# Folding the query norm into the softmax and moving attention steps up in a two-layer hybrid trunk

## Chip, core and metric

The kernel runs on one core of a Trainium2 chip as one launch. The metric is the device time of the whole launch in microseconds, of which the median of several runs is taken. TensorE multiplies matrices, VectorE, ScalarE and GpSimd work elementwise, and SyncE issues the loads.

## What is computed

The reference is a two-layer encoder trunk over 272 tokens: 16 learned meta tokens and 256 frames in chunks of 64, each of 1024 features. Each layer normalises its input, projects it by `w_in`, runs three mixers side by side, projects their outputs by `w_out`, and then applies a PEER block (product-key experts over 16384 experts). Only the attention mixer is touched by the change:

```
q = _rms(z[..., :ATTN_Q].reshape(B, L, KV_HEADS, Q_PER_KV, HEAD_DIM), q_norm_g)
k = _rms(z[..., ATTN_Q:ATTN_Q + ATTN_KV].reshape(B, L, KV_HEADS, HEAD_DIM), k_norm_g)
...
s = jnp.einsum('bcqgrd,bckgd->bcgrqk', q, k).astype(jnp.float32) * (HEAD_DIM ** -0.5)
s = s - slopes[None, :, :, None, None] * dist[:, None, None]
...
m = jnp.maximum(jnp.max(s, axis=-1, keepdims=True), sk)
p = jnp.exp(s - m)
p = p / (jnp.sum(p, axis=-1, keepdims=True) + jnp.exp(sk - m))
```

There are 8 query heads and 2 key heads of 64 features. `_rms` divides by the root of the mean square and multiplies by a learned gain. The other mixers are RWKV-7 (a recurrence over chunks of 64, with a triangular inverse in each chunk) and a convolution of 31 taps with a layer norm.

## The kernel before, in words

Activations lie feature-major: 128 features on the partitions and up to 272 tokens on the free axis. `w_in` is projected in 18 tiles of 128 columns (`NZ`), in the order RWKV, convolution, queries (tiles 12 to 15, `ZQ`), keys (16, `ZK`), values (17, `ZV`). Each weight is split into a high part (`high`, line 627, a cast on ScalarE) and a low part (`low`, line 544, a subtraction on GpSimd), and each tile is three matrix products per 128 features. `evacuate` on ScalarE copies a finished tile from PSUM to `z`, after the `high` of the tile three places ahead. GpSimd runs the lows of tiles up to 20 first, then the gating product (line 556) and the convolution (taps at line 560, sums at 569).

RWKV follows on TensorE, VectorE and ScalarE: transposes to token-major, the gram matrices of five chunks with a mask on VectorE (line 1511), then five *levels* that build the triangular inverse by doubling (`product` on TensorE, a copy on ScalarE at line 769, updates on VectorE at lines 1538 and 1541), then the *recurrence* over chunks (line 1553), the means and variances of its output (lines 1574 to 1599), and the convolution's layer norm, whose mean on TensorE waits for `s_conv`.

Attention runs in between. Each of the three engines has a generator `attention(l)` whose body is cut by `yield` into steps, and `after(steps)` at fixed places of the RWKV program runs one step. There are five places in each level: one behind the first products and four behind the updates. What is left when the places are used up runs in a loop `for _ in steps`, on TensorE behind the mean and both variances. A wait in a step holds everything behind it on its engine. The queries form three tiles: 16 meta tokens (layer 0 only), tokens 16 to 143 (144 keys), and tokens 144 to 271 (208 keys). Each tile takes two halves of four heads. Its steps are: scores of one half, of the other half, with the distance added on VectorE at line 1423, the maximum (1430 to 1433), eight exponentials on ScalarE (681), the normalisation of all heads in one product (1439), and then for each half transposes (966), copies (692), products with the values, and a copy into `cat` (698).

Ahead of the first tile stands the norm of queries and keys: squares on VectorE (1503), sums over features on TensorE by a product with a block of ones, a root on ScalarE (602), three reciprocals (1393) and five products with gains (1396) on VectorE, copies of keys and values without tokens 16 to 79 (1399 and 1400), the transposes of the values (935) and their copies (1406).

Before `w_out`, TensorE waits until VectorE has written the RWKV part of `cat`, runs 14 warming products on zeros (`warm`, 28 records) and then the projection. The scales are added and the distances applied as follows:

```
ins = v.scalar_tensor_tensor(pr[:, hh, :], dist, -SLOPES[hh] * HD ** 0.5,
                             ps[0:nq, 1 + c // 2, (c % 2) * nk:(c % 2 + 1) * nk],
                             ALU.mult, ALU.add)
...
nc.scalar.activation(pr[:, hh, :], pr[:, hh, :], ACT.Exp, bias=small[0:nq, 1, hh:hh + 1],
                     scale=HD ** -0.5, accum_out=small[0:nq, 2, hh:hh + 1])
```

## Time and profile before

| | |
|---|---|
| runs, us | 2120.01, 2122.08, 2127.78 |
| median, us | 2122.08 |
| span of the profiled execution, us | 2125.6 |
| mean granted TensorE clock over the span | 0.961 |
| busy share: TensorE, VectorE, GpSimd, ScalarE | 93%, 69%, 61%, 45% |

The profile shows one execution; its span runs from the first to the last instruction, and what lies around the span isn't shown. Busy shares are means over stages with different limits, so they say little of one stage. The mixers of layer 0 lie between about 60 and 233 us of the span, those of layer 1 between about 1120 and 1297 us; the rest is mostly the two PEER blocks. In a timeline, a row gives start, length, engine, line, operation, shapes and count of a merged group, and in brackets the idle time of the engine just before it and what ended it.

### The profile page before, as it was taken

The numbers are of one execution on the slowest core, as the hardware profiler recorded it, in microseconds if no ns is written. First come the engines' busy times: TensorE is split into PE (matmuls) and PEld (weight loads), VectorE is DVE, ScalarE is ACT, GpSimd is POOL, SyncE is SP. The second block draws the span as 40 slices with busy tenths as digits, with TensorE's granted clock in tenths as the row PEclk, the third lists the DMA queues.
The fourth block names the chain that finished last, engine by engine and source line by source line (L and its number), as shares of the span: only waits on it lengthen the run. The fifth ranks groups of instructions, "written<-read, shape, count | busy, mean of one in ns | idle before, by whom it ended". The sixth has DMA issues, their size and how long they took to land.

```text
span 2125.6 us, 43559 instructions
## 1 busy us (share of the span) xinstructions
PE 1976.9 (93%) x16496; PEld 1888.4 (89%) x16496; DVE 1458.0 (69%) x2763; ACT 963.9 (45%) x1645; POOL 1289.0 (61%) x667
## 2 busy tenths in 40 slices
PE   6857899999999999999998577999999999999999
PEld 6855899999999999999988466999999999999998
DVE  2773419994777788788757634199727777887886
ACT  5512446554333354555554124465543333555553
POOL 3798377998666633233047983789986666332430
PEclk9977899999999999999999679999999999999999
DMA  4400255565444598888743002555654445998995
GB/s 159 124 2 1 80 169 159 179 196 169 147 145 145 152 353 313 289 308 320 241 144 110 1 1 80 179 168 182 185 187 136 145 147 192 347 326 300 311 344 154
DMA packets 106236, 387.48 MB, mean 182 GB/s; under 512 B 11792, under 2 KB 12048, under 8 KB 105744
## 3 DMA queue, kind: packets, MB, share of 16 engines
q1 hardware_dynamic: 87696, 318.93, 45.8%
q0 software_dynamic: 18432, 67.12, 8.6%
q8 instruction: 67, 1.10, 0.2%
q14 instruction: 41, 0.34, 0.1%
HBM read 384.95 MB, written 1.05 MB: 182 GB/s over the span
## 4 chain that ended last, share of the span: by engine, by line
PE 60%; POOL 24%; issue 13%; DVE 1%; ACT 1%; DMA 1%; SPq 0%; POOLq 0%; ACTq 0%
PE ps L881 60%; POOL w_lo L544 14%; POOL arena L560 6%; POOL arena L569 4%; DMA arena<-lora_c 1%; POOL arena L556 0%; ACT w_hi L627 0%; DVE h L1791 0%; DVE x L1371 0%; SPq L509 0%; DVE sel L1677 0%; ACT L745 0%; ACT L602 0%; DVE x_lo L1364 0%; DVE h L1790 0%
## 5 line engine op out<-in xcount | busy, mean ns | idle before, releaser
L881 PE MATMUL ps<-x_hi,w_hi 128*128 128x240 f32 (+5 forms) x4768 | 1435.2, 325 | 29.4 <-POOL w_lo L544 10.7
L881 PE MATMUL ps<-x_hi,w_lo 128*128 128x240 f32 (+3 forms) x4768 | 1306.3, 274 | 0.0
L544 POOL TENSOR_TENSOR w_lo<-w,w_hi 128x1024 fp32r<-128x1024 f32 x346 | 868.1, 2526 | 414.7 <-ACT w_hi L627 414.4
L881 PEld LDWEIGHTS ps<-x_hi,w_hi 128*128 128x128 f32 x4768 | 905.2, 190 | 83.9 <-issue 15.2
L881 PEld LDWEIGHTS ps<-x_hi,w_lo 128*128 128x128 f32 x4768 | 909.8, 191 | 0.0
L627 ACT CAST w_hi<-w 128x1024 fp32r<-128x1024 f32 x596 | 623.2, 1046 | 348.3 <-PE ps L881 223.4
L881 PE MATMUL ps<-x_lo,w_hi 128*128 128x240 f32 (+3 forms) x2720 | 756.4, 278 | 0.0
L881 PEld LDWEIGHTS ps<-x_lo,w_hi 128*128 128x128 f32 x2720 | 519.8, 191 | 0.6
L1748 DVE TENSOR_TENSOR w_lo<-w,w_hi 128x1024 fp32r<-128x1024 f32 x250 | 305.5, 1222 | 114.8 <-ACT w_hi L627 114.4
L881 PE MATMUL ps<-arena 64*64 64x64 f32 (+9 forms) x2496 | 175.3, 276 | 59.7 <-ACT arena L769 21.1
L881 PEld LDWEIGHTS ps<-arena 64*64 64x64 f32 (+6 forms) x2496 | 151.5, 171 | 81.2 <-ACT arena L769 21.7
L846 ACT ACTIVATE arena<-ps 128x224 f32<-128x224 f32 (+29 forms) x116 | 31.2, 269 | 263.7 <-PE ps L881 263.7
L881 PE MATMUL ps<-onehots_i,onehots_j 128*128 128x128 f32 x928 | 123.9, 277 | 4.8 <-DVE onehots_i L1704 4.8
L828 ACT ACTIVATE arena<-ps 128x240 f32 (+3 forms) x140 | 51.0, 364 | 169.7 <-PE ps L881 169.5
L560 POOL TENSOR_SCALAR arena<-arena,vecs 128x272 f32<-128x272 f32 x124 | 122.2, 996 | 6.1
L881 PEld LDWEIGHTS ps<-onehots_i,onehots_j 128*128 128x128 f32 x928 | 113.5, 193 | 5.2 <-DVE onehots_i L1704 5.2
L580 POOL DMA_INDIRECT x<-v_c,sel x27 | 44.9, 1663 | 98.3 <-DVE arena L1773 52.7
L1742 DVE TENSOR_TENSOR x_hi<-arena,x_hi 128x240 fp32r<-128x240 f32 (+1 forms) x256 | 100.1, 392 | 0.9 <-ACT x_hi L855 0.9
L1713 DVE TENSOR_TENSOR arena<-arena,ps 128x4 f32<-128x4 f32 (+56 forms) x114 | 31.4, 275 | 98.4 <-ACT ps L848 98.4
L855 ACT CAST x_hi<-arena 128x240 fp32r (+3 forms) x256 | 96.9, 380 | 2.4 <-DVE arena L1723 2.4
L1632 DVE MAX8 arena<-arena 128x8 f32<-128x128 f32 (+1 forms) x102 | 25.3, 322 | 96.9 <-ACT arena L818 96.7
L569 POOL TENSOR_TENSOR arena<-arena 128x544 f32<-128x544 f32 x60 | 82.2, 1369 | 5.0
(185 smaller groups left out, 1699.1 us busy)
## 6 DMA issues: line engine op xcount, KB each, us to landing
w<-u_c SPq DMA_DIRECT2D x256, 512.0 KB, 3.6
w<-v_c SPq DMA_DIRECT2D x256, 512.0 KB, 4.4
w<-w_c SPq DMA_DIRECT2D x84, 512.0 KB, 3.6
arena<-keys_c SPq DMA_DIRECT2D x2, 1024.0 KB, 6.8
arena<-mix_c SPq DMA_DIRECT2D x2, 632.0 KB, 7.9
h<-h SPq DMA_DIRECT2D x1, 1088.0 KB, 5.1
out<-x SPq DMA_DIRECT2D x4, 256.0 KB, 2.2
arena<-lora_c SPq DMA_DIRECT2D x2, 256.0 KB, 8.0
```

What stands on the lines that cost most here:

```text
L544: g.tensor_tensor(low_of(l, n, wlo_t), low_of(l, n, wraw_t), high_of(l, n).bitcast(F32), ALU.subtract).then_inc(s_lo, 1)
L560: ins = g.tensor_scalar(dst[:, j, :], cu[:, j, k:k + T], vcol(l, "conv_w", j * CONV_K + k), vcol(l, "conv_b", j) if k == 0 else None, ALU. ...
L569: ins = g.tensor_tensor(cacc[:, :, :], cacc[:, :, :], ctmp[:, :, :], ALU.add)
L580: g.indirect_dma_start(rows[n % ROWS], None, tables[k // SLOTS], bass.IndirectOffsetOnAxis(g_idx[:, k % SLOTS:k % SLOTS + 1], 0)).then_inc ...
L627: nc.scalar.copy(high_of(l, n), low_of(l, n, wraw_t)).then_inc(s_hi, 1)
L828: nc.scalar.activation(hid[l][:, bass.ds(UN * it + i, 1), :].squeeze(1), ps[:, 1 + i % UB, 0:L.nd], ACT.Gelu_apprx_tanh).then_inc(s_gelu, 1)
L846: ins = nc.scalar.activation(hid[l][:, i, OHT * m:L.nd], u[:, OHT * m:L.nd], ACT.Gelu_apprx_tanh)
L855: nc.scalar.copy(act_pair(L, i)[0], hid[l][:, bass.ds(UN * it + i, 1), :].squeeze(1)).then_inc(s_ah, 1)
L881: return nc.tensor.matmul(out_, lhsT, rhs, start=start, stop=stop, skip_group_check=True)
L1713: v.tensor_tensor(row, row, ps[:, 1 + (L.split + k) % UB, 0:OHT * k], ALU.mult).then_inc(s_hm, 1)
L1742: v.tensor_tensor(al_, hid[l][:, i, :], ah.bitcast(F32), ALU.subtract).then_inc(s_act, 1)
L1748: v.tensor_tensor(low_of(l, n, wlo_t), low_of(l, n, wraw_t), high_of(l, n).bitcast(F32), ALU.subtract).then_inc(s_lv, 1)
```

## The change

Queries are no longer normalised. The scores are products of the raw queries in `z` with keys that carry both gains (`gain`, the product of the two) and the key's own norm. The query's norm, one number for each token and head, comes in as a column operand: `q_dist`, the root of the mean square times the slope, multiplies the distance, and `q_exp`, the reciprocal of that root with the factor of the head size, is the scale of the exponential and multiplies the maximum. The square sums of the queries are formed token-major, by products whose moving operand has two columns of the block of ones. The squares of queries and keys are taken by ScalarE as it evacuates each tile, and ScalarE also makes the reordered copy of the values and copies their transposes. The transposes of the values move up beside the square sums. There are five steps fewer ahead of the first tile on each engine, so that every later step runs five places earlier; ScalarE gets one more place behind the copies of the recurrence's output.

```
+            def evacuate_qk(l, n):
+                high(l, n + AHEAD)
+                act.wait_ge(s_use, l * NW + n + 1)
+                nc.scalar.activation(sq[:, n - ZQ, :], ps[:, 1 + n % 2, 0:T], ACT.Square).then_inc(s_q2, 1)
+                nc.scalar.copy(z[:, n, 1:T + 1], ps[:, 1 + n % 2, 0:T]).then_inc(s_ea, 1)
+            def evacuate_v(l, n):
+                high(l, n + AHEAD)
+                act.wait_ge(s_use, l * NW + n + 1)
+                nc.scalar.copy(vcat[:, 0:NMETA], ps[:, 1 + n % 2, 0:NMETA])
+                nc.scalar.copy(vcat[:, NMETA:208], ps[:, 1 + n % 2, 80:T]).then_inc(s_vc, 1)
+                nc.scalar.copy(z[:, n, 1:T + 1], ps[:, 1 + n % 2, 0:T]).then_inc(s_ea, 1)
...
@@ ScalarE, attention
-                root(qn, [(qn[:, min(c, 4), t0:t0 + n], ps[:, bank, at:at + n])
-                           for c, (bank, at, t0, n) in enumerate(Q2_AT)], 1.0 / HD,
+                root(qn, [(qn[:, 4, :], ps[:, K2_BANK, 0:T]), (q_rms, ps[:, Q2_BANK, 0:NT * AH])], 1.0 / HD,
                       res("norm_eps")).then_inc(s_qs, 1)
-                for _ in range(8):
+                act.wait_ge(s_vk, l + 1)
+                for s, (_, _, nk, (sl, b)) in enumerate(V_TILES):
+                    ins = nc.scalar.copy(vkey[0:nk, sl, b, :], ps[0:nk, V_BANKS[s % 2], (s // 2) * P:(s // 2 + 1) * P])
+                ins.then_inc(s_vkc, 1)
+                for _ in range(3):
                     yield
...
-                                                 scale=HD ** -0.5, accum_out=small[0:nq, 2, hh:hh + 1])
+                                                 scale=q_exp[0:nq, AH * s + hh:AH * s + hh + 1],
+                                                 accum_out=small[0:nq, 2, hh:hh + 1])
...
                 after(steps)
+                after(steps)
                 act.wait_ge(s_pd, PE_STEPS * l + 5)
@@ TensorE, attention
-                for c, (bank, at, t0, n) in enumerate(Q2_AT):
-                    last = mm(ps[:, bank, at:at + n], blk, sq[:, min(c, 4), t0:t0 + n], True, True)
+                mm(ps[:, K2_BANK, 0:T], blk, sq[:, NQK - 1, :], True, True)
+                for s in range(NT):
+                    q0 = TILES[s][0]
+                    for c in range(4):
+                        at = AH * s + c
+                        last = mm(ps[:, Q2_BANK, at:at + 5:4], sq[:, c, q0:q0 + P], blk[:, 0:P:HD], True, True)
                 last.then_inc(s_q2s, 1)
-                yield
-                for _ in range(7):
-                    yield
-                pe.wait_ge(s_qk, l + 1)
+                pe.wait_ge(s_vc, l + 1)
                 for s, (src, k0, nk, _) in enumerate(V_TILES):
...
-                yield
-                pe.wait_ge(s_vkc, l + 1)
+                for _ in range(4):
+                    yield
+                pe.wait_ge(s_qk, l + 1)
...
-                        last = mm(ps[0:nq, 1 + c // 2, (c % 2) * nk:(c % 2 + 1) * nk], qn[r, c, q0:q0 + nq],
+                        last = mm(ps[0:nq, 1 + c // 2, (c % 2) * nk:(c % 2 + 1) * nk], z[r, ZQ + c, 1 + q0:1 + q0 + nq],
                                   kt[r, 0:nk], True, True)
...
@@ VectorE, attention
+                yield
+                dve.wait_ge(s_qs, l + 1)
+                link(v.reciprocal(qn[:, 4, :], qn[:, 4, :]))
+                link(v.tensor_tensor(gain, vcol(l, "qg"), vcol(l, "kg"), ALU.mult))
+                link(v.tensor_scalar(q_exp, q_rms, HD ** 0.5, None, ALU.mult))
+                link(v.reciprocal(q_exp, q_exp))
+                link(v.tensor_tensor(q_dist, q_rms, mix("slope"), ALU.mult))
+                yield
+                link(v.scalar_tensor_tensor(qn[:, 4, :], z[:, ZK, 1:T + 1], gain, qn[:, 4, :], ALU.mult, ALU.mult))
+                link(v.tensor_copy(kcat[:, 0:NMETA], qn[:, 4, 0:NMETA]))
+                v.tensor_copy(kcat[:, NMETA:208], qn[:, 4, 80:T]).then_inc(s_qk, 1)
                 yield
                 yield
...
-                            ins = v.scalar_tensor_tensor(pr[:, hh, :], dist, -SLOPES[hh] * HD ** 0.5,
+                            ins = v.scalar_tensor_tensor(pr[:, hh, :], dist, q_dist[0:nq, AH * s + hh:AH * s + hh + 1],
...
-                    link(v.scalar_tensor_tensor(m_, m_, HD ** -0.5, sink, ALU.mult, ALU.max))
+                    link(v.tensor_tensor(m_, m_, q_exp[0:nq, AH * s:AH * (s + 1)], ALU.mult))
+                    link(v.tensor_tensor(m_, m_, sink, ALU.max))
```

The squares on VectorE (line 1503), the three reciprocals and five products of the old norm, and VectorE's copies of the values and of their transposes are taken out.

## Rows read from the trace of the kernel before

**Rows 1.** Timeline of GpSimd in layer 0: start us, length us, engine, line, group.
```profile
84.94 13.72 POOL L544 TENSOR_TENSOR w_lo<-w,w_hi 128x1024 fp32r<-128x1024 f32 x5 [2.14 <-ACT w_hi L627]
...
98.83 2.37 POOL L556 TENSOR_TENSOR arena<-arena 128x544 f32<-128x544 f32 x1
...
171.83 2.50 POOL L569 TENSOR_TENSOR arena<-arena 128x544 f32<-128x544 f32 x1
...
207.19 1.33 POOL L569 TENSOR_TENSOR arena<-arena 128x544 f32<-128x544 f32 x1
```

**Rows 2.** Timeline of all engines behind the convolution of layer 0.
```profile
208.57 2.18 PE L881 MATMUL ps<-arena,res 128*128 128x272 f32 x4 [6.72 <-POOL arena L569]
...
213.27 1.89 DVE L1439 TENSOR_TENSOR arena<-arena 128x1664 f32<-128x1664 f32 x1
...
224.57 0.73 DVE L1599 TENSOR_TENSOR arena<-arena 128x544 f32<-128x544 f32 x1
...
228.54 4.47 PE L881 MATMUL ps<-zeros 128*128 128x128 f32 x28
```

**Rows 3.** Windows of layer 1: gram stage, levels 0 to 4, recurrence; busy us, clock.
```profile
1155.00:1176.10 21.10, 17.33 (x391) 16.50 (x392) 14.03 (x16) 7.97 (x16) 20.08 (x18) 0.92 0.10 28
1176.10:1193.80 17.70, 5.95 (x108) 5.37 (x107) 17.25 (x20) 2.13 (x3) 16.79 (x16) 0.60 0.00 1
1193.80:1211.60 17.80, 12.36 (x140) 10.87 (x138) 8.80 (x24) 0.37 (x2) 16.89 (x16) 0.53 0.00 1
1211.60:1225.00 13.40, 9.76 (x110) 7.32 (x111) 4.64 (x9) 5.28 (x22) 12.77 (x12) 0.75 0.01 2
1225.00:1244.00 19.00, 16.19 (x173) 12.74 (x172) 4.42 (x11) 2.38 (x5) 17.99 (x18) 0.66 0.00 1
1244.00:1259.10 15.10, 6.26 (x81) 5.38 (x78) 7.97 (x13) 5.64 (x21) 14.38 (x13) 0.61 0.01 2
1259.10:1277.40 18.30, 17.59 (x340) 16.28 (x339) 3.13 (x8) 5.17 (x9) 8.27 (x8) 0.93 0.01 2
```

**Rows 4.** Timeline of GpSimd in layer 1: the convolution's last sum.
```profile
1266.47 1.34 POOL L569 TENSOR_TENSOR arena<-arena 128x544 f32<-128x544 f32 x1
```

**Rows 5.** Timeline of VectorE in layer 1.
```profile
1154.96 3.57 DVE L1503 TENSOR_TENSOR arena<-arena 128x1360 f32<-128x1360 f32 x1
...
1185.31 1.84 DVE L1393 RECIPROCAL arena<-arena 128x272 f32<-128x272 f32 x1
...
1187.60 3.82 DVE L1396 SCALAR_TENSOR_TENSOR arena<-arena,vecs 128x272 f32<-128x272 f32 x5
...
1191.96 1.18 DVE L1399 COPY arena<-arena 128x16 f32<-128x16 f32 x1
...
1196.40 1.25 DVE L1406 COPY arena<-ps 128x128 f32<-128x128 f32 x4
...
1279.03 0.91 DVE L1580 SCALAR_TENSOR_TENSOR arena<-ps,arena 128x272 f32<-128x272 f32 x2
```

**Rows 6.** Timeline of TensorE in layer 1; one product is two records.
```profile
1154.93 4.88 PE L881 MATMUL ps<-res,arena 64*64 64x64 f32 x160 [0.43 <-DVE arena L1501]
1159.75 8.32 PE L881 MATMUL ps<-arena 128*128 128x272 f32 x132
...
1224.39 1.09 PE L966 MATMUL ps<-res,arena 128*128 128x128 f32 x8
...
1292.27 5.05 PE L881 MATMUL ps<-zeros 128*128 128x128 f32 x28 [10.33 <-DVE arena L1599]
```

**Rows 7.** Windows of layer 0: level 2, and the recurrence; columns as above.
```profile
146.50:155.00 8.50, 5.93 (x126) 5.56 (x128) 3.97 (x11) 3.28 (x21) 8.05 (x8) 0.80 0.01 2
...
176.90:202.00 25.10, 23.66 (x354) 18.39 (x352) 4.62 (x13) 3.93 (x8) 23.73 (x23) 0.89 0.01 2
```

**Rows 8.** Groups by line and form of ScalarE, projection of layer 0.
```profile
L661 ACT ACTIVATE arena<-ps,sel 128x272 f32<-128x272 f32 x8 | 3.9, 491 | 5.8 <-PE ps L881 5.8
L652 ACT COPY arena<-ps 128x272 f32<-128x272 f32 x8 | 3.1, 385 | 17.4 <-PE ps L881 17.4
```

**Rows 9.** Timeline of ScalarE in layer 1: the root on the square sums.
```profile
1162.43 2.15 ACT L602 ACTIVATE arena<-ps,res 128x272 f32<-128x272 f32 x6 [0.68 <-PE ps L881]
```

More of the change, by code:

```diff
@@ L168, in constants @@
     put("mT", both(np.stack([cross(b, t, s) for b in LEVELS[1:]], 1)))
+    put("slope", np.broadcast_to(np.tile(-np.array(SLOPES) * HD ** 0.5, NT), (P, NT * AH)))
     put("distM", np.abs(np.arange(NMETA)[:, None] - np.arange(NMETA)[None]))
@@ L311, in trunk @@
         t1, t2, t3 = two(), two(), two(TP)
+        q_rms, q_dist, q_exp = (A.take(NT * AH) for _ in range(3))
+        gain = A.take(1)
         over = A.at
@@ L341, in trunk @@
         assert A.at <= over + 6 * T
[L342 removed]
+        qn = sq[:, 0:NQK, :]
         Z = Arena(z_t)
@@ L434, in trunk @@
         s_qs = sem("qk_scale_ready")
-        s_qk = sem("qk_normed")
+        s_qk = sem("keys_normed_and_query_scales_ready")
+        s_vc = sem("last_keys_v_copied")
         s_vk = sem("keys_v_in_psum")
@@ L747, in _ @@
                 nc.scalar.activation(dexc[:, :, :], lw[:, :, :], ACT.Exp).then_inc(s_ad, 1)
-                for n in range(13, NZ):
-                    evacuate(l, n, z[:, n, 1:T + 1], T)
+                for n in range(ZQ + 1, ZV):
+                    evacuate_qk(l, n)
+                evacuate_v(l, ZV)
                 steps = attention(l)
@@ L920, in attention @@
             def attention(l):
[L923 removed]
+                pe.wait_ge(s_q2, NQK * (l + 1))
                 pe.wait_ge(s_ea, l * (NZ + NQ) + NZ)
[L925 to L929 removed]
+                mm(ps[:, K2_BANK, 0:T], blk, sq[:, NQK - 1, :], True, True)
[4 more added lines that the diff above has]
+                        last = mm(ps[:, Q2_BANK, at:at + 5:4], sq[:, c, q0:q0 + P], blk[:, 0:P:HD], True, True)
+                last.then_inc(s_q2s, 1)
+                pe.wait_ge(s_vc, l + 1)
+                for s, (src, k0, nk, _) in enumerate(V_TILES):
+                    a = z[:, ZV, 1 + k0:1 + k0 + nk] if src == "z" else vcat[:, k0:k0 + nk]
+                    last = nc.tensor.transpose(ps[0:nk, V_BANKS[s % 2], (s // 2) * P:(s // 2 + 1) * P], a, ident)
+                last.then_inc(s_vk, 1)
+                for _ in range(4):
                     yield
                 pe.wait_ge(s_qk, l + 1)
[L933 to L938 removed]
                 def scores(n, s, q, nk, kt):
@@ L1384, in attention @@
             def attention(l):
-                L = LAYERS[l]
+                yield
[9 more added lines that the diff above has]
+                v.tensor_copy(kcat[:, NMETA:208], qn[:, 4, 80:T]).then_inc(s_qk, 1)
                 yield
                 yield
-                yield
-                dve.wait_ge(s_qs, l + 1)
-                for c in range(0, 5, 2):
-                    a = qn[:, c:min(c + 2, 5), :]
-                    link(v.reciprocal(a, a))
-                    yield
-                for c in range(5):
-                    link(v.scalar_tensor_tensor(qn[:, c, :], z[:, ZQ + c, 1:T + 1], vcol(l, "kg" if c == 4 else "qg"),
-                                                qn[:, c, :], ALU.mult, ALU.mult))
-                for src, dst in ((qn[:, 4, :], kcat), (z[:, ZV, 1:T + 1], vcat)):
-                    link(v.tensor_copy(dst[:, 0:NMETA], src[:, 0:NMETA]))
-                    ins = v.tensor_copy(dst[:, NMETA:208], src[:, 80:T])
-                    link(ins) if dst is kcat else ins.then_inc(s_qk, 1)
-                for _ in range(3):
-                    yield
-                dve.wait_ge(s_vk, l + 1)
-                for s, (src, k0, nk, (sl, b)) in enumerate(V_TILES):
-                    ins = v.tensor_copy(vkey[0:nk, sl, b, :], ps[0:nk, 1 + s % 2, (s // 2) * P:(s // 2 + 1) * P])
-                    link(ins) if s < len(V_TILES) - 1 else ins.then_inc(s_vkc, 1)
                 for n, s, q, nk, _ in groups(l):
```

17 lines of the change are left out of this document (6 added, 11 removed).

## The prediction

> **What bounds the kernel now.** I read the page first (TensorE is busy for 93% of the span), but the edit touches only the mixers, one stretch of about 175 us in each of the two layers. So the timelines of the engines were read there, engine by engine, and then the windows table with its cuts at the ends of the solver's levels.
>
> In layer 0 the stretch is ruled by GpSimd's convolution. It starts when the last `low` of the projection is done, runs its 31 taps with no wait, and ends at 208.5 us [rows 1]. TensorE has then waited 6.7 us to form the convolution's mean [rows 2]. What follows the convolution is a fixed tail on VectorE, whose last product into `cat` ends at 225.3 us. TensorE is not free then: the attention's last transposes and products hold it until 228.5 us, when the warming products start, and w_out behind them [rows 2].
>
> In layer 1 there is no meta tile, the attention is through before the convolution's mean, and yet the stretch is longer. The seven windows from the gram stage to the end of the recurrence add up to 122.4 us [rows 3], while the convolution ends at 1267.8 us [rows 4] and VectorE only comes to the mean at 1279.0 us [rows 5]. So layer 1 is ruled by the ping-pong of TensorE, ScalarE and VectorE through RWKV and attention, and the convolution is a floor about 10 us below it: 1267.8 plus 1.1 for the mean gives 1269 where VectorE now starts at 1279. More than 10 us there would need an earlier convolution.
>
> The two layers therefore answer differently to the same edit, and I sum them apart.
>
> **Layer 1, part by part.** *Gram stage.* The squares of q and k leave VectorE. There they ended before TensorE asked for them, so their 3.6 us are no gain on this chain [rows 5]. On TensorE the 12 records of square sums go: the 8.3 us group [rows 6] holds them ahead of the 120 gram records; ScalarE's root on their sums began 2.7 us after the group [rows 9], so I price them at 2.7. In come 2 records for k, by their share of the columns 0.5; 24 records with two columns each, for which the trace has no like. Their bounds are 0.03 us (64 by 64 records, 4.88 us for 160 [rows 6]) and 0.14 (transpositions of 128 columns, 1.09 for 8 [rows 6]); I take 0.1, as they load full 128-wide weights, so 2.4. The value transposes, 8 such records and so 1.1, move here from level 1. That is 4.0 for 2.7: +1.4 (from -0.3 to +2.4). VectorE gets, between the fourth and fifth mask and behind the fifth, one reciprocal over 272 columns, 1.84 [rows 5], four operations on 24 columns or fewer, the key's product and two copies into `kcat`. A small operation takes 0.2 alone, but up to 1.2 where GpSimd is at work (the 16-column copy, [rows 5]); I take 0.3 for each of the four, 0.7 for the product (3.82 for five [rows 5]) and 0.7 for the copies. 4.4, of which 0.8 fall into waits of 0.4 between masks. Everything behind it, the solver's start among it, is that much later. The gram stage costs +5.0 (3 to 8).
>
> *Levels.* Before, level 0 (17.7 us) is almost all VectorE, 17.25 busy [rows 3], with reciprocals and products for all of q: three reciprocals, the five products of 3.8 and the copies [rows 5], and TensorE waits for them. All of that goes. The attention's steps move up by five places, and each level has five, so each level takes over what the level behind it did. Level 0 becomes old level 1 (17.8) less the value transposes (1.1), their four copies on VectorE (1.25 [rows 5]) and TensorE's waits around both, together some 4.3: I take 13.5. Old levels 2 and 3 follow unchanged, 13.4 and 19.0. Old level 4 (15.1) lands in level 3, which has twenty more products and two more updates on each side: 17.6. Level 4 is new: RWKV's own level with the second half of the last tile's transposes and value products. For the bare level I take 8.5, a level of layer 0 in which only the meta tile's small steps ran [rows 7], and add 1.1 and 3.7 for those steps: 13.3. The levels sum to 76.8 for 83.0: -6.2.
>
> *Recurrence.* It loses the value products of one half at its head, and the transposes and value products of the other half. I take 12.0 for 18.3: -6.3 (-3 to -8; at its end it is bare, which no row of before shows).
>
> *Added in the softmax.* The exponential's scale becomes a column of `q_exp`. An activation of 272 columns takes 0.39 with constants and 0.49 with one column operand [rows 8]; no row shows two. The bounds are nothing and 0.1 for each, and I take 0.09: 8 times 0.09 is 0.7 a tile, 1.5 for two, on the path because the next level's copies are queued behind the exponentials on ScalarE. The maximum takes two small operations for one, 0.5 a tile with its wait for GpSimd: +1.0. The distance factor from a column rather than a constant I price at nothing: the product's scalar operand was a column in the removed key and query products, and they show no more than the masks.
>
> Layer 1: +5.0 - 6.2 - 6.3 + 2.5 = **-5.0 us** (from +3 to the floor, -10, or -11.5 with the convolution below).
>
> **Layer 0.** *Start of the convolution.* ScalarE's squares, 0.3 to 0.4 each beside the evacuation [rows 8], stand in the projection, where ScalarE waited 17.4 us for TensorE over eight copies [rows 8], so they are hidden but for one: the `high` of the 17th tile, behind the first square, is 0.3 late, and GpSimd's last five lows run without a gap behind it [rows 1]. Without that cover in the other tiles, five squares would cost 1.5 to 2. Against it, VectorE's squares (3.6 us [rows 5]) no longer meet the last low and the gating product, which took 2.37 where a product of that size takes 1.33 [rows 1]: -1.0, and some -0.4 in the low. *Its run.* The last tile's normalisation, 1.89 on VectorE, ran after the convolution [rows 2]; it now runs inside. The tap's sum beside the like step of the middle tile took 2.50 for 1.33 [rows 1]: +1.2. Together the convolution ends where it did, give or take 1.
>
> [...]
>
> *Is the chain ready in time?* Softmax, first transposes and first value products of the last tile now stand before the convolution's mean, in TensorE's own queue. The recurrence took 25.1 [rows 7], and TensorE waited 6.7 for the convolution. It gives up the middle tile's second half and the last tile's scores. It takes in one half's transposes and products and the normalisation, of which both halves took 15.3 from 213.3 to 228.5 [rows 2], so some 8.5; and the maxima and exponentials ahead of them, for which I estimate 9, partly beside other work. By the working for layer 1 the levels give back about what the gram stage costs. That spends the 6.7 and leaves the end between 1 before and 3 behind the convolution's: no slack. Queued behind are the last two states, the mean of y, and the convolution's mean.
>
> *The tail.* From the convolution's end to the last product of `cat` took 16.8 [rows 1, 2]. Into it now come the transposes of the last half, 1.1 to 2.0 on TensorE ahead of both variances: +1.5. The warming products then start at about 226.8 rather than 228.5, but after an idle TensorE: in layer 1 they took 5.05, here 4.47 [rows 2, 6]. Gain 1.7 - 0.6: **-1.0 us** (from +4 with a chain late by 5, to -4 with a shorter convolution and no transposes in the way).
>
> **Sum.** -5.0 - 1.0 = -6.0 us. The profiled span is 2125.6, which becomes 2119.6. Which of the three runs was profiled isn't recorded; the highest, 2127.8, is 2.2 above the span, the median 3.5 below it. The terms are differences, so against the median of 2122.1 I predict **2116.1 us**, 0.3% less. 0.5%, 10.6 us, is about what a measurement of this kernel can tell from no change.
>
> **Rivals.**
> *Both layers go to the floor.* Less VectorE work lets layer 1's chain fall below the convolution (-10 to -11.5) and layer 0's tail is free of attention (-3): 2108. For it: VectorE was 17.25 of 17.7 busy in level 0 [rows 3]. Against it: the clock granted in the levels was 0.53 to 0.75 [rows 3], so a level's own products are slow, and one level more runs without cover.
> *Nothing is left.* The longer gram stage, pointer operands and waits behind GpSimd eat the gain in layer 1, and layer 0's chain overtakes the convolution by 3: 2122.
> *Slower.* TensorE waits for the last tile's normalisation between two states of layer 0's recurrence, with states, y and both means behind it. Up to an end at about 209 this is free; every us beyond is paid whole. It must reach 215 to undo layer 0 and layer 1 together as forecast, and 226 to cost 0.5%; with layer 1 only even, an end at 220 gives 2132. The row for it: the exponentials there need maxima that VectorE reaches only behind the solver's last update.
> *The edit doesn't do what it says:* the five removed products may have been hidden. Level 0's row speaks against it: TensorE was busy for 6.0 of 17.7.
>
> **Chances.** Forecast and its neighbours (2111.5 to 2120) 0.47; floor 0.27; nothing left (2120 to 2126) 0.16; slower than that 0.10, of which 0.07 beyond 2132.7. Faster by over 0.5%: the floor's 0.27. Slower: 0.07. Within: 0.66. The range, 2106 to 2125, leaves out some 0.1 above and a few hundredths below.
>
> **What would show it.** In layer 1: level 0 near 13.5 us, VectorE no longer filled in it, the gram stage some 5 longer, VectorE's start on the convolution's mean at about 1274 on this scale. In layer 0: GpSimd still the one waited for at the mean, with a wait of 2 us or less; the last GpSimd tap within 1 us of where it was relative to the last projection tile; the warming products right behind the last `cat` product and no attention product ahead of them. I am wrong if TensorE waits for the last tile's normalisation for more than 3 us, if the 24 two-column records take over 3.4, or if exponentials with two column operands grow by more than 0.1 each.

## The result and the profile after

The changed kernel takes 2134.07 us (median of 7 runs, 2131.38 to 2137.42), the kernel before 2125.36 in the runs beside them (7 runs, 2120.01 to 2128.89): a ratio of 1.0044 [1.0031, 1.0057], slower by 0.44% where 0.3% faster was predicted, and outside the range. The profiled span is 2132.2 us.

The mixers were compared by a stretch that has the same ends in every kernel here: from ScalarE's evacuation of the values' tile to the first product of w_out. It took 136.7 us in layer 0 and 142.5 in layer 1 before; it takes 147.7 and 139.7 after. So layer 1 gained 2.9, layer 0 lost 11.1, and their sum, +8.2, is most of the 8.7 between the medians; both are from one profiled execution of each kernel. Below, "chain" is the time from the start of a stretch to VectorE's start on the mean of y, and "conv mean" that to its start on the convolution's mean.

Layer 0 first. These are the windows of the changed kernel, gram stage, levels 0 to 4 and recurrence (columns: window, length, busy time and records of TensorE, weight loads, VectorE, ScalarE and GpSimd, granted clock):

```profile
94.34:122.00 27.66, 20.18 (x410) 19.34 (x410) 16.01 (x25) 8.09 (x20) 26.28 (x25) 0.83 0.06 22
122.00:130.06 8.06, 6.38 (x122) 5.86 (x118) 5.64 (x21) 1.33 (x3) 7.70 (x8) 0.54 0.01 2
130.06:139.93 9.87, 6.62 (x104) 6.13 (x106) 4.55 (x9) 3.92 (x21) 9.32 (x10) 0.64 0.01 2
139.93:151.01 11.08, 9.02 (x156) 8.38 (x154) 5.45 (x11) 1.15 (x4) 10.49 (x10) 0.81 0.01 1
151.01:169.53 18.52, 8.84 (x121) 7.38 (x118) 9.60 (x19) 5.94 (x21) 17.57 (x16) 0.59 0.00 1
169.53:189.11 19.58, 17.28 (x127) 11.80 (x126) 0.98 (x4) 2.96 (x6) 18.57 (x18) 0.59 0.00 1
189.11:218.19 29.08, 20.29 (x317) 17.60 (x318) 11.89 (x24) 7.45 (x23) 14.57 (x14) 0.68 0.01 2
```

Level 0 is short, as it should be without the norm. Levels 3 and 4 are not: 18.5 and 19.6 us at a mean granted clock of 0.59. It was 0.50 from 158 to 179 us and again from 185 to the end of level 4, 25 of the 38 us of these two levels. The same cuts of the kernel before give, for its layer 0:

```profile
96.11:117.70 21.59, 17.42 (x392) 16.59 (x394) 14.45 (x17) 8.35 (x17) 20.57 (x18) 0.93 0.09 29
117.70:135.42 17.72, 5.97 (x108) 5.39 (x105) 17.27 (x20) 2.14 (x3) 16.81 (x16) 0.60 0.00 1
...
154.54:164.21 9.67, 7.85 (x153) 7.18 (x149) 5.08 (x11) 1.16 (x4) 9.13 (x9) 0.91 0.01 2
164.21:176.92 12.71, 6.67 (x82) 5.33 (x80) 6.12 (x13) 5.20 (x21) 12.08 (x11) 0.66 0.01 1
```

With its levels 1 and 2 (11.1 and 8.0 us) the five levels took 59.2 before and take 67.1 now; the gram stage is 6.1 longer, the recurrence 4.0 (25.1 before [rows 7]). The chain ends 18.0 us later, at 123.8 of the stretch.

What stands at its end is TensorE's timeline (start, length, line, shapes, count; in brackets the idle time before and what ended it):

```profile
184.20 4.37 PE L908 MATMUL ps<-arena 64*128 64x208 f32 x28 [0.76 <-ACT arena L723]
190.91 13.02 PE L908 MATMUL ps<-arena 64*128 64x208 f32 x248 [2.33 <-DVE arena L1443]
...
211.93 1.97 PE L994 MATMUL ps<-res,arena 128*128 128x128 f32 x8 [4.77 <-DVE arena L1460]
213.83 1.78 PE L908 MATMUL ps<-arena 64*64 64x64 f32 x24
215.97 5.75 PE L908 MATMUL ps<-arena 128*128 128x272 f32 x20 [0.36 <-ACT arena L808]
221.65 1.19 PE L908 MATMUL ps<-arena,res 128*128 128x272 f32 x4
...
236.13 6.19 PE L908 MATMUL ps<-zeros 128*128 128x128 f32 x28 [6.83 <-DVE arena L1618]
```

The last tile's scores (208 keys) stand ahead of the solver's last product. At 211.93 TensorE waits 4.8 us for the last tile's normalisation with the last states of the recurrence queued behind; at 221.65 it forms the convolution's mean and waits for nobody, where before it waited 6.7 us for GpSimd [rows 2]. GpSimd had been done since 204.5:

```profile
97.36 1.24 POOL L562 TENSOR_TENSOR arena<-arena 128x544 f32<-128x544 f32 x1
...
203.15 1.33 POOL L575 TENSOR_TENSOR arena<-arena 128x544 f32<-128x544 f32 x1
```

The first row is the gating product, 1.24 for 2.37 [rows 1]; the convolution ends 2.3 us earlier in its stretch than before.

Layer 1 of the changed kernel, in the cuts of [rows 3] (the first window starts with the gram products):

```profile
1173.90:1193.20 19.30, 12.04 (x199) 11.55 (x200) 14.64 (x24) 2.02 (x9) 18.39 (x17) 0.68 0.00 1
1193.20:1209.68 16.48, 10.65 (x144) 9.65 (x140) 9.96 (x21) 2.09 (x3) 15.57 (x15) 0.60 0.00 1
1209.68:1226.57 16.89, 12.36 (x107) 8.63 (x108) 4.80 (x9) 6.01 (x22) 16.08 (x15) 0.50 0.00 1
1226.57:1244.28 17.71, 14.65 (x174) 11.34 (x173) 5.47 (x11) 2.38 (x5) 16.80 (x16) 0.79 0.01 1
1244.28:1263.11 18.83, 8.73 (x123) 7.84 (x122) 9.48 (x18) 6.38 (x21) 17.82 (x17) 0.60 0.00 1
1263.11:1272.32 9.21, 7.78 (x142) 6.97 (x141) 0.97 (x2) 2.98 (x6) 8.76 (x9) 1.00 0.01 3
1272.32:1284.15 11.83, 10.98 (x283) 10.27 (x280) 3.11 (x8) 3.09 (x5) 4.04 (x4) 1.00 0.02 4
```

The levels add up to 79.1 us (83.0 before), the recurrence to 11.8 (18.3).

### The profile page after: what moved, and what is told of

Its sections match the earlier page's. It is cut to its first block, busy times and chain, and to the rows that moved or that the text cites. A ratio compares the mean times of both kernels' runs of the same rounds, so it can differ in the third digit from the quotient of the medians.

```text
span 2132.2 us, 43614 instructions
## 1 busy us (share of the span) xinstructions
PE 1984.9 (93%) x16524; PEld 1897.2 (89%) x16524; DVE 1433.6 (67%) x2750; ACT 968.1 (45%) x1659; POOL 1277.9 (60%) x667
## 4 chain that ended last, share of the span: by engine, by line
PE 59%; POOL 24%; issue 14%; DVE 1%; ACT 1%; DMA 1%; SPq 0%; POOLq 0%; ACTq 0%
PE ps L908 59%; POOL w_lo L550 14%; POOL arena L566 6%; POOL arena L575 4%; DMA arena<-lora_c 1%; ACT w_hi L633 0%; DVE h L1810 0%; DVE x L1400 0%; SPq L515 0%; DVE sel L1696 0%; ACT L770 0%; ACT L608 0%; DVE x_lo L1393 0%; DVE h L1809 0%; POOL arena L562 0%
## 5 line engine op out<-in xcount | busy, mean ns | idle before, releaser
L908 PE MATMUL ps<-arena 64*64 64x64 f32 (+8 forms) x2524 | 184.0, 285 | 59.1 <-ACT arena L795 27.4
L908 PEld LDWEIGHTS ps<-arena 64*64 64x64 f32 (+4 forms) x2524 | 158.8, 180 | 82.9 <-ACT arena L795 28.0
```

The source lines that it names most:

```text
L908: return nc.tensor.matmul(out_, lhsT, rhs, start=start, stop=stop, skip_group_check=True)
```

## Experiments

The first theory, M: the move put the last tile's scores and softmax of layer 0 among the solver and the recurrence, where before they stood in the wait for GpSimd. Its rival, F: the fold's own work (gram stage, column operands) is the loss. All four kernels change the kernel after; `HOLD` is the number of idle places put back ahead of the first tile, by layer, on all three engines.

```
-                for _ in range(4):
+                for _ in range(4 + HOLD[l]):        # TensorE; ScalarE 3 + HOLD, VectorE 2 + HOLD
                     yield
```

**All five places back**, `HOLD = (5, 5)`.

> Stretch means: from ScalarE's evacuation of the values' tile to the first w_out product (before: 136.6 us in layer 0 and 142.5 in layer 1; changed kernel: 147.7 and 139.7). Here the fold stays and the five places are given back in both layers. Theory M (the move put the last tile's scores and softmax of layer 0 among solver and recurrence): layer 0 falls to 134 to 136, the convolution is waited for again; layer 1 ends near 138 to 140; the whole is 4 to 8 us below before. Rival F (the fold's own work, gram stage and column operands, made layer 0 late): layer 0 stays above 142 and the whole within 3 us of the changed kernel.

2114.06 us (6 runs), ratio to before 0.9957 [0.9942, 0.9972]; layer 0 132.2, layer 1 132.9. The fold with its transfers to ScalarE, in the old places, is faster than the kernel before by 0.43%, and the move costs 20 us on top. F falls. M is right that layer 0 comes back, and by 2 us more than it said; it missed layer 1, where the move costs 6.7 us as well, and so the whole (10.5 below before, where it said 4 to 8). TensorE is again the one that waits for GpSimd, and the convolution bounds layer 0:

```profile
206.18 2.18 PE L909 MATMUL ps<-arena,res 128*128 128x272 f32 x4 [7.45 <-POOL arena L576]
```

**Places back in layer 0 alone**, `HOLD = (5, 0)`.

> The five places are given back in layer 0 alone. M: layer 0 as in the run before this one (134 to 136), layer 1 as in the changed kernel (139.7 give or take 1), the whole some 4 to 6 us below before and 13 to 15 below the changed kernel. F: no more than 3 us below the changed kernel.

2119.95 us (12 runs), ratio 0.9987 [0.9972, 1.0002]; layer 0 130.5, layer 1 139.5. Layer 0 is whole, 3.5 below what M said, layer 1 as in the changed kernel: the layers' losses are separate.

**Constant scale**, the exponential without its column operand; the query's norm is left out of it.

```
-   scale=q_exp[0:nq, AH * s + hh:AH * s + hh + 1],
+   scale=HD ** -0.5,
```

> The changed kernel with the exponential's scale a constant again, so that the query norm is left out of the exponential. M: each exponential 0.09 us shorter, 8 a tile; 1.5 us less in layer 1 (two tiles) and about 2 less in layer 0 (three tiles), the whole about 3.5 below the changed kernel. F: layer 0 gets back 6 or more of its 11 us.

2133.27 us; layer 0 145.0, layer 1 139.3. The exponentials shrink by the 0.09 each that was forecast (first row after, second here), and of it 2.8 and 0.4 us reach the stretches. The whole is only 0.8 below the changed kernel where 3.5 was expected, and one run can't tell 0.8 from nothing:

```profile
156.36 0.49 ACT L705 ACTIVATE arena<-arena 128x144 f32<-128x144 f32 x1
```
```profile
159.88 0.40 ACT L705 ACTIVATE arena<-arena 128x144 f32<-128x144 f32 x1
```

**Three places back**, `HOLD = (3, 3)`.

> Three of the five places given back in both layers. In layer 0 the last tile's scores then stand behind the solver, its transposes behind the convolution's mean. M: layer 0 131 to 136, below the version with all five back because less attention is left behind the convolution; layer 1 between 137 and 141. F: layer 0 above 142.

2122.33 us; layer 0 138.1, layer 1 135.8. M's 131 to 136 and 137 to 141 are both missed, and F's 142 is not reached: layer 0 is not whole at three, and both layers stand between none and five places back.

Then the last tile was held back by itself, and a second theory, C, was tried: TensorE idles while ScalarE runs a softmax, its granted clock falls to 0.50, and the solver's products behind it run at half speed. Rival S: the chain of copies and updates sets the levels whatever the clock.

**Last tile late**: five idle places ahead of the last tile, in layer 0 only.

```
                     if q == 0:
+                        for _ in range(LATE if s == 2 and l == 0 else 0):   # LATE = 5, on all three engines
+                            yield
```

> The changed kernel with five idle places ahead of the last tile in layer 0 alone: its steps stand where they stood in the kernel before, those of the meta tile and of the middle tile stay five places up. Layer 1 is as changed. Theory M (the loss in layer 0 is the last tile's alone, whose scores and softmax fall between the solver's last products and into the recurrence): layer 0's stretch from the values' evacuation to w_out, 147.7 us as changed and 132.2 with every place given back, falls to 132 to 134, layer 1 stays at 139 to 140, the whole at about 2118 to 2120. Rival (each moved step costs, whichever tile it belongs to, because the level that takes it in grows): layer 0 ends halfway, at 138 to 142, the whole at 2124 to 2128.

2129.83 us; layer 0 140.8, layer 1 139.6. M's 132 to 134 is missed and the rival's 138 to 142 met (its 2124 to 2128 is not): 6.9 of the 15.6 us return. But this execution lost time ahead of what the edit touches, and that is not the placing's. One level shows the clock by itself. Level 2 here and level 2 of the changed kernel run the same instructions; at 0.50 it takes 14.90 us, there at 0.81 11.08:

```profile
144.59:159.49 14.90, 12.84 (x157) 11.82 (x154) 5.01 (x12) 1.16 (x4) 14.17 (x14) 0.50 0.00 1
```

This level ends before the last tile begins, so the run doesn't refute M.

**Products on zeros behind the scores**, in the changed kernel and with all places back.

```
                         scores(n, s, 1, nk, kt)
-                        for _ in range(4):
+                        for i in range(4):
                             yield
+                            if s and i == 1:
+                                pe.wait_ge(s_tsc, n + 2)
+                                warm(14, 1)
```

> The changed kernel with 14 products on zeros on TensorE one place behind the second half of each tile's scores (both big tiles, both layers), that is in the wait for ScalarE's exponentials. In the changed kernel the granted clock was 0.50 from 158 to 179 us and from 185 to 194 us of layer 0, where 96 products of 64 by 64 took 9.66 us (0.10 each). Theory C (the levels are long because TensorE's clock falls while it waits for the exponentials, and the solver's products behind them run at half speed): the granted clock stays above 0.8 there, these products take 0.05 to 0.06, layer 0's stretch falls from 147.7 to 136 to 141 and layer 1's from 139.7 to 135 to 137, the whole to about 2120. Rival S (the chain of waits sets the levels, the products' speed adds little): both stretches within 2 us of the changed kernel or longer by the added products, 2132 to 2138.

> The kernel with all five places given back in both layers, with the same 14 products on zeros one place behind the second half of a tile's scores. Without them: 2114.1 us, layer 0 132.2, layer 1 132.9. Theory C: layer 1 falls to 129 to 131, layer 0 stays at its convolution (131 to 132.5), the whole 2110 to 2112. Rival S: 2113 to 2118, no gain or the added products' time on top.

2133.66 us, layer 0 146.5, layer 1 139.0; and 2112.53 us, layer 0 131.9, layer 1 133.0. The first lies in S's range and the second in neither theory's, but neither decides: in the first, the 14 products ended at 159.9 us, the wait at 163.4, and the clock fell just ahead of its end (1.00 from 162 to 163 us, 0.58 from 163 to 164), so the products behind ran at 0.50 as before (163 to 183 us).

**Bridged softmax**, the changed kernel again, with more products on zeros, so that TensorE idles for no longer than 0.9 us between the middle tile's scores and its transposes.

```
-                                warm(14, 1)
+                                warm(28, 1)
...
+                        if s:
+                            warm(6, 1)
                         pe.wait_ge(s_tn, n // 2 + 1)
```

> The changed kernel with 28 products on zeros on TensorE one place behind the second half of each big tile's scores, and 6 more ahead of its transposes, in both layers. With 14 the products ended 3.6 us before the exponentials, TensorE idled, and the granted clock was 0.50 from 164 to 183 us of layer 0 all the same; 28 last to the exponentials' end. Theory C (the move fills the levels with waits for a softmax, behind which TensorE runs at half its clock; by busy time times clock the levels of layer 0 hold 33.3 us of work at the full clock against 26.1 with the places given back, while the busy time itself is 54.0 against 35.2, so 11 to 12 of the loss are clock): the granted clock in the last two levels of layer 0 is above 0.8, the last level 12 to 15 us for 19.6, layer 0's stretch 138 to 142 for 147.7, layer 1 136 to 138 for 139.7, the whole at 2120 to 2126. Rival S (the chain of copies, exponentials and updates sets the levels): the clock rises, the last levels stay within 1.5 us of 18.5 and 19.6, the whole is 2131 to 2136.

2124.78 us in one run; layer 0 138.5, layer 1 136.4: C's numbers but for the last level (15.5, where 12 to 15 was said), and S falls. Three windows of 3 us of the changed kernel, and three of this one, at like work:

```profile
158.00:161.00 3.00, 0.51 (x10) 0.51 (x12) 0.00 (x0) 2.74 (x11) 2.83 (x3) 0.50 0.00 0
167.00:170.00 3.00, 3.00 (x42) 2.38 (x38) 0.98 (x2) 0.75 (x2) 2.92 (x3) 0.50 0.00 0
173.00:176.00 3.00, 3.00 (x44) 2.43 (x42) 0.00 (x0) 0.43 (x1) 2.82 (x4) 0.50 0.00 0
```
```profile
157.00:160.00 3.00, 3.00 (x30) 3.00 (x29) 1.38 (x4) 2.61 (x11) 2.92 (x3) 1.00 0.00 0
166.00:169.00 3.00, 3.00 (x52) 2.08 (x49) 0.98 (x2) 1.05 (x2) 2.82 (x4) 1.00 0.02 5
169.00:172.00 3.00, 2.88 (x50) 2.00 (x48) 0.00 (x0) 0.50 (x2) 2.82 (x4) 1.00 0.00 0
```

In the first, TensorE idles for 7.9 us, up to 160.5, until the exponentials and the copy behind them are done, and the products behind them run at 0.50; in the second it idles there for 0.9 us and they run at 1.00. The same 96 products of 64 by 64 take 9.66 us in the one, from 166.6, and 5.58 in the other, from 166.3. Levels 3 and 4 take 15.1 and 15.5 us at mean clocks of 0.95 and 0.83, for 18.5 and 19.6, the zeros included.

**Both, and the bridge in the other placings.** The last tile late and bridged; places back and bridged; the kernel before, bridged.

> The changed kernel with five idle places ahead of the last tile in layer 0 and the 28 and 6 products on zeros in the waits of both big tiles. Layer 0's stretch was 147.7 as changed, 140.8 with the last tile late, 138.5 with the bridging. If clock and last tile are two causes, layer 0 comes to the convolution's floor, 131 to 133.5, the whole with layer 1 at 136.4 to 2117 to 2120. If the late tile gained because TensorE waits less at half its clock, that is if the two are the same microseconds, layer 0 stays at 136 to 139, the whole at 2122 to 2125.

> All places given back in both layers, and the 28 and 6 products on zeros. Without them 2114.1 us, layer 0 132.2, layer 1 132.9. If the move made the clock's loss: layer 0 stays at its convolution (130.5 to 132.5), layer 1 at 131.5 to 133.5, the whole at 2112 to 2115. If the bridging helps any placing in layer 1, where TensorE waits for exponentials as well: layer 1 falls by about 3, as in the changed kernel, to the convolution's floor of 130, the whole to 2110 to 2111.

> The kernel before with the 28 and 6 products on zeros in the waits of both big tiles. Its levels ran at a granted clock of 0.53 to 0.75 in layer 1 and 0.55 to 0.91 in layer 0, so the clock was low ahead of the change too. If the clock costs the kernel before what it costs the changed one: layer 1, 142.5, falls by 2 to 4; layer 0, ruled by the convolution, stays at 136.7 within 1; the whole 2119 to 2122. If the loss is the move's: layer 1 stays within 1, the whole 2123 to 2127.

2117.21, 2117.45 and 2124.72 us, one run each. The chain of layer 0, in us of its stretch, one execution each. In brackets stands when VectorE takes up the first distance addition of the middle tile, which is ahead of the first zeros:

| | unbridged | bridged |
|---|---|---|
| as changed | 123.8 (52.3) | 116.8 (53.2) |
| last tile late | 109.9 (57.5) | 103.2 (52.3) |
| all places back | 103.1 (56.3) | 96.2 (52.8) |

The chain gains about 7 in each row, but not by the same means. As changed, the two executions stand nearly alike when the zeros begin, and behind that point the bridged one takes 63.6 for 71.5 us; the runs with the constant scale and with 14 products, both unbridged, take 68.8 and 69.0 there. So in the changed kernel the low clock in the levels behind the softmax is a second cause of the loss, worth some 5 to 8 us. In the other two rows most of the difference is there before the first zeros, where the edit does nothing: behind them it is 1.5 us with the last tile late (50.9 for 52.4) and 3.4 with all places back (43.4 for 46.8). The runs with eight places back in layer 1, below, have the layer 0 of the third row. Their chains end at 97.6 (52.8) and 103.1 (56.4) unbridged and at 105.5 (61.0) bridged. The last, bridged, is later than the unbridged ones, and 9.3 later than the other bridged one. All of the 9.3 is there at the end of level 2, ahead of the zeros, and 4.9 of it arose in that level. It is the first row for the chain of 96.2, the second for that of 105.5:

```profile
142.16:152.12 9.96, 7.90 (x152) 7.22 (x150) 4.38 (x12) 1.16 (x4) 9.41 (x10) 0.91 0.01 2
148.18:163.08 14.90, 12.84 (x157) 11.82 (x154) 5.03 (x11) 1.16 (x4) 14.17 (x14) 0.50 0.00 1
```

What a bridge is worth to layer 0's chain in the other placings is therefore not shown, and in the kernel before its chain was longer with it (108.5 for 105.8). How the 20.7 us that five places cost the chain divide isn't shown either: 13.9 are the last tile's by the first column, 19.1 if only the time behind the bracketed point is compared.

With places back such differences lie in the wait for GpSimd: for chains from 96.2 to 105.5 the conv mean is at 112.7 to 113.5. As changed nothing covers them. In the stretch the late tile alone gave back only 6.9 of its chain's 13.9: its softmax then falls behind the mean of y (conv mean 116.0, and 24.9 us from there to w_out for 19.2 as changed). Late and bridged, the conv mean is back at 112.8, but the stretch only at 134.8, between its two expectations. There and with places back (layer 0 136.9 for 132.2) the zeros of the last tile stand behind the conv mean, ahead of both variances, and what follows the conv mean takes 21.9 and 23.4 us, where places back alone took 17.7 to 19.4; in the timeline with places back:

```profile
207.99 8.25 PE L909 MATMUL ps<-zeros 128*128 128x128 f32 x56
```

In layer 1 the executions of each placing stand alike up to the zeros (within 0.5 us), and the bridge gave the chain 2.4 us as changed, 1.6 with places back, 3.5 before; the move costs 5.9 unbridged and 5.1 bridged. So in layer 1 the clock's share is not one that the move made. The kernel before gained 3.0 us in the stretch of layer 1 by the bridge, as the first theory had it, and lost 0.9 in layer 0; its time lies in the range of the other theory, but as one run against one it decides nothing.

**The norm's work again on VectorE**, with all places back: two reciprocals of 544 columns and four products, without a reader, in level 0.

```
+                for c in range(0, 4, 2):
+                    link(v.reciprocal(qn[:, c:c + 2, :], qn[:, c:c + 2, :]))
+                    yield
+                for c in range(4):
+                    link(v.scalar_tensor_tensor(qn[:, c, :], z[:, ZQ + c, 1:T + 1], vcol(l, "qg"), qn[:, c, :],
+                                                ALU.mult, ALU.mult))
```

> All five places given back in both layers, and VectorE does the old norm's work again without a reader: two reciprocals of 544 columns and four products of 272 behind the key's, in places of level 0 where the kernel before had them. Nothing waits for the results. Theory V (what the fold gains is VectorE's time in level 0, which was 17.25 busy of 17.7): layer 1, 132.9 without this work and 142.5 in the kernel before, goes back to 140 to 143; layer 0's solver ends some 8 to 10 us later, inside the slack that it has to the convolution's mean (9.7 us), so its stretch stays at 131 to 134; the whole at 2121 to 2124. Rival (the gain came from the transfers to ScalarE, squares and copies): layer 1 stays within 2 us of 132.9, the whole under 2117.

2135.12 us; layer 1 143.6, layer 0 144.1. In this one run layer 1 answers as theory V says (140 to 143, by 0.6 more): the fold gains because VectorE no longer holds level 0. Layer 0 missed its expectation by 10, and the whole by 11, which tells what layer 0's slack is. Its chain, 113.6 for 103.1, ends less than 1 us behind the conv mean of 112.8 that it had without this work, yet the conv mean went to 119.7. Between the two means VectorE has to do this:

```profile
209.90 1.82 DVE L1451 SCALAR_TENSOR_TENSOR arena<-arena,ps 128x208 f32<-128x208 f32 x4
211.76 1.89 DVE L1458 TENSOR_REDUCE arena<-arena 128x8 f32<-128x1664 f32 x1
...
214.38 0.91 DVE L1607 SCALAR_TENSOR_TENSOR arena<-ps,arena 128x272 f32<-128x272 f32 x2
```

That is the last tile's distance addition and maximum, the part of its softmax ahead of the exponentials, which with an early chain runs while TensorE waits for GpSimd. The wait of 7.45 us is not free time: a chain that is 10 later pushes this work behind the convolution, and what follows the conv mean is 5.0 longer besides.

**Squares on VectorE**, with all places back.

```
-                nc.scalar.activation(sq[:, n - ZQ, :], ps[:, 1 + n % 2, 0:T], ACT.Square).then_inc(s_q2, 1)
...
+                v.tensor_tensor(sq[:, 0:5, :], z[:, ZQ:ZQ + 5, 1:T + 1], z[:, ZQ:ZQ + 5, 1:T + 1],
+                                ALU.mult).then_inc(s_q2, 1)
```

> All five places given back in both layers, and the squares of queries and keys in one product on VectorE, as before, instead of five on ScalarE beside the evacuation. The prediction's step: VectorE's squares meet GpSimd's gating product (2.37 us with them, 1.24 without) and so start the convolution later. By it the convolution ends 1 to 1.5 us later in both layers (110.5 and 111.5 with the squares on ScalarE), layer 0, which it rules, is 133 to 134 for 132.2, layer 1 within 1 of 132.9, the whole 2114 to 2117. Rival: the earlier end of the convolution has another cause (the values' copies, the norm's operations that no longer run beside the taps), and it stays within 0.4 of 110.5.

2117.47 us. The gating product is back at 2.36 us, as the prediction's step says, but the convolution ends only 0.7 and 1.0 later than with all places back (111.2 and 112.5), hardly outside what the other kernels with ScalarE's squares show (110.0 to 111.3 and 111.2 to 112.4). Layer 0 is 131.2, no longer, and layer 1 136.5. 3.0 of layer 1's 3.5 us are one level of like records at a clock of 0.55 for 0.67. Layer 0 and the whole miss what was expected, and the size of the step is inconclusive.

**Eight places back in layer 1**, `HOLD = (5, 8)`: a first run, then timed, then bridged.

> All five places given back in layer 0, eight in layer 1: three places later than in the kernel before. From five up to places as before, layer 1 went from 139.7 by 135.8 (three back) to 132.9 (five back). If a later place keeps gaining some 1.3 us, layer 1 comes to 129 to 131 (its convolution ends at 111.5 and the mean stands at 115.2, so no more than 3 to 4), the whole at 2110 to 2112. Rival: the steps that no longer fit ahead of the means of the recurrence's output hold TensorE behind them, and layer 1 is 133 to 138, the whole 2114 to 2119.

> The kernel with all places given back in layer 0 and eight in layer 1, timed in five rounds. One look gave 2110.7, with both layers at their convolution (its end at 110.7 and 112.3 of the stretch, the mean 2.3 and 1.2 behind). If the two layers are at that floor, the median is 2110 to 2113, 0.5 to 0.7% under the kernel before, and 1 to 4 us under the kernel with five places given back in both (2114.1). If the one look was a lucky one: 2113 to 2116, no difference from five and five.

> All places given back in layer 0, eight in layer 1, and the 28 and 6 products on zeros. Without them 2112.0 us with both layers at their convolution. Both theories: no gain, 2109 to 2113; more than 2114 if 6.8 us of products on zeros delay the steps behind them, which are the last ones ahead of the convolution's mean here.

2110.72 us in one run, 2111.99 in six, within what was expected of the floor: ratio 0.9951 [0.9931, 0.9970], the fastest kernel here, 22 us under the changed one, though its interval doesn't part it from five and five. Layer 1's stretch is 132.3 and 132.6, not the 129 to 131 expected: its chain fell by 3, but the conv mean stands at the convolution (113.5, with its end at 112.3). The bridged one is 2120.18 us, in the branch of its expectation (more than 2114) where the zeros delay the last steps. Layer 0, 135.2, has the zeros behind its conv mean as above; layer 1 is at 134.9 with its chain 2.1 later.

## Why the prediction was wrong, step by step

*Layer 1* came near in its sums, in part by luck. Levels and softmax were to take 76.8 + 2.5 = 79.3 us and take 79.1, but single levels are off by up to 4 that cancel. The recurrence was to take 12.0 and takes 11.8. The gram stage was mis-sized: +5.0 within bounds of 3 to 8, measured +7.0 from the tile's end to the first level. The two-column records cost near what was taken, 26 records in 3.30 us with two of the key's among them, for 2.9. VectorE's small operations did not: a one-column product and a copy took over a us each, and ended within 0.15 of the GpSimd sum beside them (which ended at 1183.81 and 1187.23):

```profile
1182.67 1.15 DVE L1418 TENSOR_TENSOR arena<-vecs 128x1 f32<-128x1 f32 x1
1183.86 0.18 DVE L1419 TENSOR_SCALAR arena<-arena 128x24 f32<-128x24 f32 x1
...
1185.97 1.38 DVE L1425 COPY arena<-arena 128x192 f32<-128x192 f32 x1
```

The distance factor was priced at nothing. It took 0.06 us more for each of the eight records of a big tile, 0.5 a tile; four of them in layer 0, before and after:

```profile
203.71 1.57 DVE L1423 SCALAR_TENSOR_TENSOR arena<-arena,ps 128x208 f32<-128x208 f32 x4
```
```profile
199.25 1.82 DVE L1443 SCALAR_TENSOR_TENSOR arena<-arena,ps 128x208 f32<-128x208 f32 x4
```

In all layer 1 gained 2.9 for 5.0.

*Layer 0* failed at "Is the chain ready in time?", in the sentence "By the working for layer 1 the levels give back about what the gram stage costs. That spends the 6.7 and leaves the end between 1 before and 3 behind the convolution's". The gram stage cost +6.1, and the levels gave back nothing: +7.9. In layer 1 a level hands its work to the one ahead and the last becomes bare. Layer 0 has a third tile, so nothing becomes bare: its level 3 took in the middle tile's softmax from level 4, and level 4 took in its second half's value products and the last tile's scores, which the recurrence had held. Nor did I price those products at the clock of the place they move to (0.59 in both levels). The recurrence took 29.1 for 25.1. The chain is 18.0 later, and only 4 of these stay hidden: the conv mean went from 114.7 to 128.5.

I also took the wait of 6.7 us for room. From 201.9 to 208.6 it held the last tile's distance addition (the row at 203.71 above) and its maximum on VectorE, and the run with the norm's work showed that this work counts; moving it ahead of the wait emptied the wait instead of using it.

*The slower rival* is what happened, its wait among it (4.8 us where I wrote that more than 3 would prove me wrong). Its price came near: every us of the end beyond 209 was to be paid whole. TensorE formed the convolution's mean at 221.7, that is at 223.4 on the scale of before, 14.4 beyond, and layer 0 lost 11.1, the tail behind being 2.8 shorter. VectorE came to the mean of y at 218.2 and to the convolution's at 222.9.

```profile
218.19 0.92 DVE L1593 SCALAR_TENSOR_TENSOR arena<-ps,arena 128x272 f32<-128x272 f32 x2 [3.33 <-PE ps L908]
...
222.88 0.92 DVE L1599 SCALAR_TENSOR_TENSOR arena<-ps,arena 128x272 f32<-128x272 f32 x2 [3.00 <-PE ps L908]
```

Its chance, 0.07 to 0.10, rested on the working above.

*The rest of layer 0.* The tail from conv mean to w_out fell from 22.0 to 19.2 us, more than the gain of 1.0 forecast. The convolution ended 2.3 earlier, outside "give or take 1": the moved normalisation, which I let run inside it at +1.2, came 5.5 us behind its end. In layer 1 the two did meet in the changed kernel:

```profile
1256.26 1.96 DVE L1460 TENSOR_TENSOR arena<-arena 128x1664 f32<-128x1664 f32 x1
...
1257.04 2.38 POOL L575 TENSOR_TENSOR arena<-arena 128x544 f32<-128x544 f32 x1
```

The sum took 2.38 us where the one ahead of it took 1.34, so the price there is 1.0, near the 1.2 taken. The sum ended 1.2 after the normalisation. The tap ahead of the sum overlapped the normalisation's first 0.7 us, and neither was more than 0.1 longer for it. Exponentials grew by 0.09, as taken.

*What stays open:* the sizes in the table are from one execution each, and the chain of layer 0 in kernels with the same layer 0 code came out at 103.1, 97.6 and 103.1 unbridged, with the recurrence at 0.81, 0.91 and 0.81 of the clock. Why the clock falls in one execution of a level and not in another was not found. So the split of layer 0's loss between the move's parts and the clock stays open beyond what the whole move costs. Why a place costs about 1.2 us in layer 1's chain (5.9 for five) was measured, not taken apart.

## What to carry to other kernels

When a change both removes work and moves steps, time the two apart: here the removal gained 0.43%, and the move that came with it lost twice that. The wait of 6.7 us for GpSimd in layer 0 was cover for what ran inside it (the last tile's distance addition and maximum); before moving steps out of such a wait, list what ran inside, on every engine, and what the places they move to already hold. Price the moved products at the clock granted in the new place (0.59 in levels 3 and 4 of layer 0), and ask which slack had been absorbing a low clock until now. When two single executions are compared, start the comparison at the point where the edit begins: what differs ahead of it is not the edit's.

## What was not expected of the hardware

TensorE's granted clock stayed at 0.50 while its records left no gap: from 167 to 176 us of layer 0 it was busy for 9.00 of 9.00 us at 0.50, after idling for 7.9 us through a softmax. With that idle time filled by products on zeros, like records (busy 5.88 of 6.00 us, from 166 to 172) ran at 1.00. The same 156 or 157 records of one level took 9.0 us at 0.81 and 12.8 at 0.50. The chain of layer 0 ended at different times in two executions without any change in that layer's code: at 97.6 and 103.1 in one placing, at 96.2 and 105.5 with the bridge, where 4.9 of the 9.3 us arose in one level, at 0.91 in the one and 0.50 in the other.
